# Forgetting attention in six units of 1024 score columns, its result summed feature-major, and the keys normed in the queries' buffer

## The edit

The 32 units become six units of 1024 score columns in two banks: two with eight heads of the first query tile, four with four heads of the second. The mask is added by VectorE in the banks, the maxima of a unit come from one reduction, and the probabilities are divided by their sums before they are turned, in one multiply. VectorE and ScalarE each copy out half of the turned unit. The product with the values takes the values as weights and the turned probabilities as moving data, and so writes the result feature-major; `o_tok` and its transposes are gone. The keys are normed and scaled in `y_aug`, the queries' buffer, ahead of the last two projections, and VectorE and ScalarE take turns in copying out the turned keys.

```diff
--- before.py
+++ after.py
@@ -114,6 +114,9 @@
 
 
 UNITS = [(0, 2 * i, 2) for i in range(4)] + [(1, i, 1) for i in range(8)]
+
+
+FUNITS = [(0, 0, 4), (0, 4, 4)] + [(1, 2 * i, 2) for i in range(4)]
 
 
 def unit_blocks(u):
@@ -302,9 +305,9 @@
         qkv = proj.rearrange("p (a n) -> p a n", a=NT)
         q_t = scr[0:AUG, 0:4096].rearrange("p (h t) -> p h t", h=NH)
         k_t = scr[0:AUG, 4096:8192].rearrange("p (h t) -> p h t", h=NH)
-        o_tok = yacc
-        pb = [qkv[:, 0, i * 512:(i + 1) * 512] for i in range(3)]
-        ptb = [qkv[:, 1, i * 512:(i + 1) * 512] for i in range(3)]
+        fpu = [proj[:, 0:1024], proj[:, 1024:2048], yacc_b[:, 0:1024]]
+        fptu = [proj[:, 3072:4096], proj[:, 4096:5120]]
+        fmx, fsm, frg = ([yacc_b[:, 1024 + 24 * k + 8 * i:1032 + 24 * k + 8 * i] for i in range(3)] for k in range(3))
 
         kvt = scr[:, 4096:5120].rearrange("p (a n) -> p a n", a=NT)
         kk2 = scr[:, 5120:6144].rearrange("p (b g t) -> p b g t", b=2, g=GRP)
@@ -999,23 +1002,14 @@
                     output_light(p, QUADS - 1)
                 scatter(N_HEAVY - 1)
 
-            def attention(units, scores, turn, values):
-
-                for i in range(units + 2):
-                    if i < units:
-                        scores(i)
-                    if 1 <= i <= units:
-                        turn(i - 1)
-                    if i >= 2:
-                        values(i - 2)
-
             def forgetting():
                 all_out()
 
-                def to_heads(src):
+                def to_heads(src, shared=False):
+
 
                     for h2 in range(NH // 2):
-                        b = take()
+                        b = take("act" if shared and h2 % 2 else "dve")
                         for i in range(2):
                             for t in range(NT):
                                 a = (t * NH + 2 * h2 + i) * AUG
@@ -1043,46 +1037,62 @@
                         g.wait("q_ready")
                         to_heads(y_aug)
                 g.wait("k_ready")
-                to_heads(h_aug)
-                all_out()
-                turned = {}
-
-                def scores(i):
-                    t, h = i // NH, i % NH
-                    b = bank[4 + i % 2]
-                    if i >= 2:
-                        pe.wait_ge(sems("probs_ready"), i - 1)
+                to_heads(y_aug, shared=True)
+
+                def scores(u):
+
+                    t, r0, pairs = FUNITS[u]
+                    if u >= 2:
+                        pe.wait_ge(sems("f_probs"), u - 1)
                     L = P * (t + 1)
-                    qh = q_t[:, h, t * P:(t + 1) * P]
-                    if t:
-                        mm(b[:, 0:t * P], qh, k_t[:, h, 0:t * P], start=True, stop=True)
-
-                    mm(b[:, t * P:L], qh, k_t[:, h, t * P:L], start=True, stop=False)
-                    mm(b[:, t * P:L], ident[:, :], cneg[:, :], start=False, stop=True
-                       ).then_inc(sems("scores_full"), 1)
-
-                def turn(i):
-                    t = i // NH
-                    pe.wait_ge(sems("probs_ready"), i + 1)
-                    b = take()
-                    for k in range(t + 1):
-                        last = nc.tensor.transpose(b[:, k * P:(k + 1) * P], pb[i % 3][:, k * P:(k + 1) * P],
-                                                   ident[:, :])
-                    filled(last)
-                    turned[i] = made["dve"]
-
-                def values(i):
-                    t, h = i // NH, i % NH
-                    b = take()
-                    pe.wait_ge(sems("evacuated"), turned[i])
-                    for k in range(t + 1):
-                        last = mm(b[:, 0:HD], ptb[i % 3][:, k * P:(k + 1) * P],
-                                  qkv[:, k, 2 * D + h * HD:2 * D + (h + 1) * HD], start=(k == 0), stop=(k == t))
-                    filled(last)
-
-                attention(NT * NH, scores, turn, values)
-                all_out()
-                to_features(lambda t, k: o_tok[:, t, k * P:(k + 1) * P])
+                    for r in range(pairs):
+                        for i in range(2):
+                            h = 2 * (r0 + r) + i
+                            last = mm(bank[4 + 2 * (u % 2) + i][:, r * L:(r + 1) * L], q_t[:, h, t * P:(t + 1) * P],
+                                      k_t[:, h, 0:L], start=True, stop=True)
+                    last.then_inc(sems("f_scores"), 1)
+
+                def turn(u):
+
+                    pe.wait_ge(sems("f_scaled"), u + 1)
+                    if u:
+                        pe.wait_ge(sems("f_turned_dve"), u)
+                        pe.wait_ge(sems("f_turned_act"), u)
+                    for c in range(8):
+                        last = nc.tensor.transpose(bank[c // 4][:, c % 4 * P:(c % 4 + 1) * P],
+                                                   fpu[u % 3][:, c * P:(c + 1) * P], ident[:, :])
+                    last.then_inc(sems("f_turned"), 1)
+
+                def values(u):
+
+                    t, r0, pairs = FUNITS[u]
+                    half, at_ = r0 // 4, r0 % 4
+                    group = 2 * t + half
+                    pe.wait_ge(sems("f_turned_dve"), u + 1)
+                    pe.wait_ge(sems("f_turned_act"), u + 1)
+                    if group >= 2 and at_ == 0:
+                        pe.wait_ge(sems("f_out"), group - 1)
+                    for r in range(pairs):
+                        for n in range(t + 1):
+                            for i in range(2):
+                                h = 2 * (r0 + r) + i
+                                c = 4 * i + r * (t + 1) + n
+                                last = mm(bank[2 + half][i * HD:(i + 1) * HD, (at_ + r) * P:(at_ + r + 1) * P],
+                                          qkv[:, n, 2 * D + h * HD:2 * D + (h + 1) * HD],
+                                          fptu[u % 2][:, c * P:(c + 1) * P], start=(n == 0), stop=(n == t))
+                    last.then_inc(sems("f_values"), 1)
+
+                for u in range(len(FUNITS) + 3):
+                    if u < len(FUNITS):
+                        scores(u)
+                    if u == 0:
+
+                        all_out()
+                    if 2 <= u < len(FUNITS) + 2:
+                        turn(u - 2)
+                    if u >= 3:
+                        values(u - 3)
+                pe.wait_ge(sems("f_out"), 4)
 
             def shared_kv():
                 all_out()
@@ -1835,8 +1845,7 @@
                 g.done(v.tensor_tensor(dst, dst, gain[0:p, :].unsqueeze(1).to_broadcast([p, heads_, HD]), ALU.mult))
 
             def forgetting():
-                k_aug = h_aug.rearrange("p (a h w) -> p a h w", a=NT, h=NH)
-                q_aug = y_aug.rearrange("p (a h w) -> p a h w", a=NT, h=NH)
+                q_aug = k_aug = y_aug.rearrange("p (a h w) -> p a h w", a=NT, h=NH)
                 sums = scr[:, 8864:8896].rearrange("p (a h) -> p a h", a=NT)
 
                 def projected(s):
@@ -1854,8 +1863,8 @@
                                            AX, ALU.add))
                     rstd_of(P, 32, 1.0 / HD)
 
-                def heads_out(dst):
-                    for h2 in range(NH // 2):
+                def heads_out(dst, step=1):
+                    for h2 in range(0, NH // 2, step):
                         out_of(v.tensor_copy(dst[:, 2 * h2:2 * h2 + 2, :],
                                              full()[0:AUG, :].rearrange("p (k t) -> p k t", k=2)))
 
@@ -1889,32 +1898,61 @@
                     src = qkv[:, t, D:2 * D].rearrange("p (h v) -> p h v", v=HD)
                     g.done(v.tensor_tensor(src, src, rstd[:, t * NH:(t + 1) * NH].unsqueeze(2).to_broadcast(
                         [P, NH, HD]), ALU.mult))
-                projected(6)
-                projected(7)
                 g.done(v.tensor_scalar(k_aug[:, :, :, HD + 1], sums, -1.0, None, ALU.mult))
                 g.done(v.memset(k_aug[:, :, :, HD], 1.0))
                 for t in range(NT):
                     g.done(v.tensor_tensor(k_aug[:, t, :, 0:HD], qkv[:, t, D:2 * D].rearrange("p (h v) -> p h v", v=HD),
                                            row("qk_g", HD, HD).unsqueeze(1).to_broadcast([P, NH, HD]), ALU.mult),
                            "k_ready" if t else None)
-                heads_out(k_t)
-                for i in range(NT * NH + 2):
-                    if i < NT * NH:
-                        t = i // NH
-                        dve.wait_ge(sems("scores_full"), i + 1)
-                        g.done(v.tensor_reduce(nmx[:, 0, i % 4:i % 4 + 1], bank[4 + i % 2][:, 0:P * (t + 1)], AX,
-                                               ALU.max, negate=True), "max_ready")
-                    if 1 <= i <= NT * NH:
-                        k = i - 1
-                        L = P * (k // NH + 1)
-                        out_of(v.tensor_copy(ptb[k % 3][:, 0:L], full()[:, 0:L]))
-                    if i >= 2:
-                        k = i - 2
```

(80 more changed lines are left out.)

## What the kernel has to compute

```python
def forgetting_attention(xn, w_in, b_f, q_gain, k_gain, w_out):
    proj = xn @ w_in
    q = rms_norm_2(proj[..., :HD].reshape(B, T, N_HEADS, HEAD_DIM_2), q_gain)
    k = rms_norm_2(proj[..., HD:2 * HD].reshape(B, T, N_HEADS, HEAD_DIM_2), k_gain)
    v = proj[..., 2 * HD:3 * HD].reshape(B, T, N_HEADS, HEAD_DIM_2)
    log_f = jax.nn.log_sigmoid((proj[..., 3 * HD:] + b_f).astype(jnp.float32))
    c = jnp.cumsum(log_f, axis=1).transpose(0, 2, 1)
    ...
    def block(i):
        ...
        s = jnp.einsum('bhqd,bhkd->bhqk', qb, k, preferred_element_type=jnp.float32) * scale
        s = s + cb[..., :, None] - c[..., None, :]
        s = jnp.where(kpos[None, :] <= qpos[:, None], s, -jnp.inf)
        p = jax.nn.softmax(s, axis=-1)
        return jnp.einsum('bhqk,bhkd->bqhd', p.astype(v.dtype), v)
    ...
    return o @ w_out
```

## Where the time went without the edit

| what | us |
|---|---|
| median of 3 runs | 2491.12 (2490.77 to 2497.73) |
| profiled execution, its own time | 2498.62 |
| its span in the profile | 2496.8 |
| TensorE (PE) busy | 2355.4 (94%) |
| VectorE (DVE) busy | 687.3 (28%) |
| ScalarE (ACT) busy | 330.2 (13%) |

### One profiled run, no edit

One profiled execution on the slowest core, in us unless ns is written; L12 is line 12 of the kernel. 1 busy time (PEld: TensorE's weight loads), 2 busy tenths in 40 slices (PEclk: granted clock), 3 DMA queues, 4 the chain that ended last, 5 costly groups with the idle time before them and its releaser, 6 DMA issues.

```text
span 2496.8 us, 31026 instructions
## 1 busy us (share of the span) xinstructions
PE 2355.4 (94%) x13042; PEld 1664.4 (67%) x13042; DVE 687.3 (28%) x1473; ACT 330.2 (13%) x855; POOL 10.0 (0%) x36
## 2 busy tenths in 40 slices
PE   2999999998899999999999999998999999589999
PEld 2776777785666666676676666556677766456776
DVE  5662133443200010001001110135522224662222
ACT  1311000311000000000000000110211120241111
POOL 0000000000000000000000000000000000000000
PEclk9989999998899999999999999988999999699999
DMA  9743577400899979997998899922044443103440
GB/s 408 280 155 135 205 306 305 184 27 9 342 390 379 378 306 377 381 377 313 380 378 355 328 387 382 381 99 104 1 155 153 155 169 127 76 1 152 152 151 17
DMA packets 55406, 584.24 MB, mean 234 GB/s; under 512 B 6256, under 2 KB 6640, under 8 KB 8432
## 3 DMA queue, kind: packets, MB, share of 16 engines
q1 hardware_dynamic: 53424, 577.73, 58.3%
q10 hardware_dynamic: 1856, 4.68, 0.5%
HBM read 581.34 MB, written 1.05 MB: 233 GB/s over the span
## 4 chain that ended last, share of the span: by engine, by line
PE 89%; DVE 8%; ACT 1%; issue 1%; DMA 1%; SPq 0%; DVEq 0%; ACTq 0%
PE bank L769 18%; PE bank L887 17%; PE bank L783 9%; PE bank L898 8%; PE bank L914 8%; PE bank L583 7%; PE bank L605 5%; PE bank L931 4%; PE bank L741 4%; PE bank L556 1%; PE bank L566 1%; PE bank L876 1%; PE bank L954 1%; DMA ring<-in_stream 1%; DVE proj L1394 1%
## 5 line engine op out<-in xcount | busy, mean ns | idle before, releaser
L769 PE MATMUL bank<-h_t,ring 128*128 128x256 f32 x2112 | 468.1, 380 | 2.5 <-DVE h_t L1358 1.7
L769 PEld LDWEIGHTS bank<-h_t,ring 128*128 128x128 f32 x2112 | 402.2, 191 | 83.6 <-issue 28.7
L887 PEld LDWEIGHTS bank<-scr,ring 128*128 128x128 f32 x3584 | 410.6, 192 | 63.8 <-issue 63.8
L887 PE MATMUL bank<-scr,ring 128*128 128x128 f32 x3584 | 425.6, 277 | 2.4 <-issue 2.4
L1731 DVE TENSOR_TENSOR scr<-bank,scr 128x128 f32<-128x128 f32 x168 | 48.9, 291 | 765.6 <-ACT scr L2351 765.6
L783 PE MATMUL bank<-ring,proj 128*128 128x512 f32 x528 | 237.4, 592 | 0.2
L898 PE MATMUL bank<-ring,scr 128*128 128x512 f32 x448 | 216.2, 605 | 0.0
L914 PE MATMUL bank<-ring,scr 128*64 128x256 f32 x1792 | 205.7, 382 | 0.0
L914 PEld LDWEIGHTS bank<-ring,scr 128*64 128x64 f32 x1792 | 123.7, 137 | 99.1 <-issue 42.5
L1585 DVE SCALAR_TENSOR_TENSOR proj<-bank,cols,proj 128x254 f32<-128x254 f32 (+1 forms) x176 | 76.7, 477 | 347.2 <-ACT proj L2330 342.6
L783 PEld LDWEIGHTS bank<-ring,proj 128*128 128x128 f32 x528 | 100.2, 190 | 100.3 <-issue 94.9
(11 more groups left out here) (414 smaller groups left out, 1507.1 us busy)
## 6 DMA issues: line engine op xcount, KB each, us to landing
ring<-in_stream SPq DMA_DIRECT2D x366, 1536.0 KB, 8.1
gate<-in_b_ada ACTq DMA_DIRECT2D x3, 512.0 KB, 10.2
x<-in_x ACTq DMA_DIRECT2D x1, 1024.0 KB, 12.0
out<-x SPq DMA_DIRECT2D x4, 256.0 KB, 2.0
cols<-in_cols SPq DMA_DIRECT2D x1, 965.5 KB, 6.3
ws<-in_sgu_w ACTq DMA_DIRECT2D x2, 256.0 KB, 7.0
proj<-in_b_ada ACTq DMA_DIRECT2D x1, 512.0 KB, 4.2
gate<-in_final_g ACTq DMA_DIRECT2D x1, 512.0 KB, 3.7
```

Source lines behind the costliest of these rows:

```text
L769: last = mm(b[:, u * T:(u + 1) * T], w[:, u, k, :], h_t[:, k, :], start=(k == 0), stop=(k == KD - 1))
L887: last = mm(bank[i][:, u * CAP:(u + 1) * CAP], w[:, u, k, :], hg[:, k, 0:CAP], start=(k == 0), stop=(k == KD - 1))
```

## Expected

The prediction took a serial stretch of 61.6 us, not TensorE or the weight stream, as the bound. The out-projection starting 21 us earlier, less 2 us for a low clock, gave 2472 us, range 2465 to 2481.

## On the chip

New time over old: 0.9911, so faster.

The kernel after takes 2473.52 us (median of 4 runs, 2470.27 to 2478.86) against 2494.43 us before (median of 4, 2490.77 to 2499.24). The ratio is 0.9911, with a 95% interval of 0.9895 to 0.9928: 0.9% faster, about 21 us.

A forecast was written before the change was run, and what follows sets the result against it.

The forecast's parts named there:

- a low clock behind the stretch: At the start of the out-projection: TensorE's low clock, after holes in the units, was to give back 2 us.
- no turn into features: At the end of the attention: the final transposes and copies were to go, 3.7 us.
- Keys normed earlier: Ahead of the key transposes: the keys' last multiply moves before the last two projections, removing a wait of 3.7 us.
- Shared copies and overlapping scores: Between key transposes and scores: ScalarE shares the evacuation and first scores overlap its tail, saving about 3 us.
- The units themselves: The six attention units: VectorE binds them, about 4.8 us for the first two, 4.3 for the other four, 30 with output copies.
- the forecast's step: VectorE's time for one attention unit of the second query tile, with its gaps: about 4.3 us.
- filling and draining: First and last attention unit: waits before the first scaling and the last unit's turn, values and copy, about 7 us more.
- the table load: In the filling of the first unit: a load the first scaling waits for, 1.3 us.
- the exponentials with their sums: In the filling of the first unit: eight exponentials at 0.37 us and the read of their sum, about 0.5 each.
- The strongest way to slower: Units and out-projection at 1.2 GHz: some 9 and 28 us more outweigh the 21, giving 2507 us; chance of slower 0.02.

## Review

### Why the prediction was right

The forecast was 2472 us, and 2473.5 was measured. The stretch between the last projection and the out-projection was to be 21 us shorter; it was so by 21.4. Of these 21 us the forecast gave back 2 for a low clock behind the stretch, so that its gain was 19 us, from a median before of 2491.1 us of three runs; measured were 20.9, from 2494.4 us of four. That the totals lie only 1.5 us apart is in part luck: the gain taken too small and the first median, 3.3 us below the later one, nearly cancel.

**The main cause** is the new form of the attention units. With the six units and their feature-major result alone, the keys and their copies left as they were, the stretch fell from 61.7 to 47.0 us, which is 14.7 of the 21.4. The kernel before did 32 rounds of four small VectorE instructions: of 128 columns 0.29 us each, of 256 columns 0.42, a reciprocal 0.16, a scaled copy 0.28. The first tile's sixteen units took 1.17 us each at full clock and 1.49 at half. In the new form 1024 columns take 1.22 us in one instruction. That VectorE's instruction count mattered is shown by leaving 31 reciprocals out of the kernel before: the first tile's steps fell from 1.17 to 1.00 us. The Trainium skill, "VectorE: DVE Perf Modes", in its section on the TRN2 errata, says that instructions which read SBUF pay a fixed extra cost each, and gives (N+151)/0.96 ns for a float32 add of N columns; this case's traces agree, and for copies and maxima that read banks too: 291 ns for 128 columns, 424 for 256, 691 for 512, 1224 for 1024. Beyond that the result needs no turn into features, four transposed banks and their copies, 3.7 us. What each of the other parts of the new form brings (the wide instructions, the mask add on VectorE, ScalarE's half of the copies, the feature-major product) was not run apart.

**Keys normed earlier.** The forecast read 3.7 us from the idle time ahead of the key transposes. That wait is gone in the kernel after, and it is there again, 3.65 us, when the keys are built late.

**Shared copies and overlapping scores.** The forecast was about 3 us. From transposes to scores it is 3.5 us instead of 6.5: 3.0. Of it, 1.3 came from the six-unit form without ScalarE's help, as the scores start before the last keys are copied, and 1.7 from the help. ScalarE's help brought 1.3 us more that were counted as a cost: its exponential table is loaded at once behind its last copy, and no longer behind the first maximum. With the help undone the load is back on the path.

**The units themselves: the step that was mis-read.** The prediction said that VectorE binds them, at 4.3 us for a unit of the second tile, and that TensorE's low clock would cost 2 us, at the start of the out-projection. The out-projection lost nothing: it ran at 1.00 from its first matmul, 27.7 us as before. The low clock came earlier, inside the units: TensorE stood idle 3.8 us for the exponentials of the first unit, and for the next 12 us its granted clock was 0.53, busy 11.88 of 11.90 us. The steps between mask adds there were 5.05 and 4.96 us, and VectorE waited 4.1 us in all for scores, which the forecast had at nothing. At full clock the forecast's step holds: with eight matmuls, whose result nobody reads, put into that hole the clock stayed at 1.00 for the next units, and the steps were 4.10, 4.23 and 4.67 us, without a wait for scores.

Other terms, taken too large, covered this. From the first scores to the out-projection 37 us were forecast, 30 of VectorE's work with its gaps and 7 for filling and draining. Measured were 36.8: 28.3 of work with its gaps, 4.4 for filling and draining, and the 4.1 of waits. The filling was shorter by the table load (1.3 us) and by the exponentials with their sums, 0.34 us each and not 0.5, which is another 1.3 for eight. So this part of the total is right because errors cancel.

How much the half clock costs the new kernel is not settled. An estimate from the waits is 3.5 us: 4.1 us of waiting for scores, less the 0.6 that stood before the third unit at full clock as well, with four unread matmuls in the hole. Those matmuls brought 1.0 us (39.3 instead of 40.3), as the half clock came later, behind another wait, and lasted 7.5 us. With the mask put back on TensorE the clock was full throughout and VectorE did 5.3 us less, yet the stretch was only 2.4 us shorter, 37.9 us: there TensorE's own work, without a gap, made rounds of 4.8 to 5.0 us.

**The strongest way to slower** was a half clock through units and out-projection. Its first half was seen once, in the kernel before: in the one run with its mask matmuls left out, TensorE stayed at half clock through all 32 units, and the stretch was 70.7 us instead of 61.7. Whether the missing matmuls were the reason is not shown. The second half did not come even there: the out-projection began at full clock.

The Trainium skill, "TensorE: Matmul & The Clock Gate", in the section on HAM oscillation, describes TensorE falling back to its lower clock behind waits, again and again in a loop. By that rule the new form, with its holes, would fall back once per hole; the trace agrees for the first hole of 3.8 us, and not for the later one of 2.57 us, behind which the granted clock stayed at 1.00. With four unread matmuls in the first hole the clock fell behind a wait of only 1.6 us, and with eight behind one of 2.57. So the length of a single wait does not foretell the fall in these traces.

### What to carry to other kernels

Where many small rounds run between engines, count instructions before columns: with 0.16 us of fixed cost in each (128 columns take 0.29 us and 256 take 0.42, so 128 more cost 0.13), one maximum over 1024 columns (1.22 us) replaces eight of 128 (2.3 us). The rows of a neighbouring stage that already has the same form price a rebuild well; what they did not price here is the first round, where TensorE waited and came back at half clock. Look at the granted clock of the stage window by window: in the new kernel TensorE made VectorE wait at 1.2 GHz and not at 2.4. And before work is moved off the engine that binds, add up what the other one would then do in a round: with the mask back on TensorE its round was 4.8 to 5.0 us, longer than VectorE's 3.5.

### What the runs showed that I had not expected

With less work for TensorE the kernel took longer, in its one run: without the 64 mask records in the 32 units the granted clock stayed at 0.50 for 53 us, TensorE's records covered 52.6 of them, and the stretch was 9 us longer. With these records it had come back to 1.00 after 9 us. That the missing records kept the clock low is not shown: the unchanged kernel before once took 2515.28 us, at a mean granted clock of 0.961 against 0.959 here, and no trace of that run was kept. And with more work for TensorE the new kernel's stretch was 2.4 us shorter: with the mask on TensorE the granted clock was 1.00 throughout, though the adds taken from VectorE have a part in that.

The load of ScalarE's table for the exponentials cost nothing where ScalarE had copied the last keys just ahead of it: 1.28 us at 1731.60, ended before the first maximum was there. Where VectorE made all the copies, the load came at 1740.85, behind the first maximum, and the first exponentials waited for it.
